# A decoder layer with product-key retrieval: another share of work between ScalarE, VectorE and TensorE, and other request times for weight tiles

**Trace summary.** How to read it: one execution, slowest core, us unless ns; L and a number is a source line. 1 busy time by engine, 2 the same in 40 slices (tenths; PEclk the granted TensorE clock), 3 DMA queues, 4 the chain that set the end, 5 groups by cost and what they waited for, 6 DMA issues and landing times.

```text
span 3479.4 us, 32347 instructions
## 1 busy us (share of the span) xinstructions
PE 2977.7 (86%) x8994; PEld 1677.8 (48%) x8994; DVE 2264.4 (65%) x4801; ACT 886.6 (25%) x1663; POOL 1765.5 (51%) x1595
## 2 busy tenths in 40 slices
PE   8999799999999899778778577777988898888897
PEld 7887444444444344334333233444555555555554
DVE  5555777666787668786677798674555555544555
ACT  4763121223333233121111115981000000100000
POOL 0000577777777777777456676444333343323431
PEclk9999899999999999988989789989999999999998
DMA  5222799999999999999777799779988888888885
GB/s 191 95 97 92 293 348 386 399 367 372 373 389 378 360 359 374 396 382 378 272 265 273 284 330 350 288 283 352 335 318 314 333 328 306 304 306 325 314 321 180
DMA packets 320097, 1079.44 MB, mean 310 GB/s; under 512 B 32320, under 2 KB 65088, under 8 KB 318912
## 3 DMA queue, kind: packets, MB, share of 16 engines
q0 software_dynamic: 221184, 805.40, 61.7%
q1 hardware_dynamic: 97456, 267.46, 20.9%
q10 hardware_dynamic: 1296, 4.72, 0.3%
HBM read 1052.29 MB, written 25.17 MB: 310 GB/s over the span
## 4 chain that ended last, share of the span: by engine, by line
PE 55%; DVE 15%; DMA 15%; issue 5%; ACT 3%; POOL 3%; DVEq 2%; ACTq 1%; SPq 0%; POOLq 0%
PE ps L1066 15%; DMA du<-u_t_dram 12%; PE ps L1100 10%; PE ps L1109 9%; PE ps L862 8%; PE ps L871 6%; DVE u_area L1538 6%; PE ps L965 3%; DMA v_rows<-peer_v_dram,id_now 2%; POOL v_rows L528 2%; ACT right L743 1%; PE ps L886 1%; DMA u_area<-peer_u_dram,id_now 1%; POOL u_area L518 1%; ACTq L745 1%
## 5 line engine op out<-in xcount | busy, mean ns | idle before, releaser
L528 POOL DMA_INDIRECT v_rows<-peer_v_dram,id_now x768 | 904.9, 1178 | 815.0 <-DVE acc L1563 438.4
L1066 PE MATMUL ps<-v_rows,diag 128*128 128x512 f32 x2080 | 967.7, 622 | 242.8 <-ACT diag L710 184.7
L518 POOL DMA_INDIRECT u_area<-peer_u_dram,id_now x768 | 831.8, 1083 | 307.2 <-issue 208.5
L1066 PEld LDWEIGHTS ps<-v_rows,diag 128*128 128x128 f32 x2080 | 408.3, 200 | 758.4 <-issue 517.0
L1538 DVE CUSTOM_DVE_ANT_0 u_area<-u_area,x_now 128x1024 f32<-128x1024 f32 x512 | 603.6, 1223 | 91.1 <-DMA u_area<-peer_u_dram,id_now 84.0
L1100 PE MATMUL ps<-v_area,du 128*128 128x256 f32 x2048 | 508.4, 405 | 162.3 <-DMA du<-u_t_dram 161.9
L1100 PEld LDWEIGHTS ps<-v_area,du 128*128 128x128 f32 x2048 | 410.7, 204 | 303.6 <-DMA du<-u_t_dram 214.6
L1563 DVE SCALAR_TENSOR_TENSOR acc<-v_rows,wact,acc 128x1024 f32<-128x1024 f32 x245 | 314.6, 1284 | 23.3 <-issue 1.6
L1538 DVE CUSTOM_DVE_ANT_0 u_area<-u_area,x_area 128x1024 f32<-128x1024 f32 x256 | 306.5, 1220 | 8.0 <-DMA u_area<-peer_u_dram,id_now 2.9
L536 POOL CAST id_now<-ids 128x16 uint32<-128x16 uint16 x48 | 26.5, 552 | 534.0 <-DVE ids L1475 533.9
L862 PE MATMUL ps<-x_area,w_area 128*128 128x512 f32 x640 | 279.9, 592 | 0.0
(11 more groups left out here) (215 smaller groups left out, 3118.4 us busy)
## 6 DMA issues: line engine op xcount, KB each, us to landing
du<-u_t_dram SPq DMA_DIRECT2D x128, 512.0 KB, 7.4
dv<-peer_v_dram SPq DMA_DIRECT2D x128, 512.0 KB, 5.9
w_area<-w_mix_dram SPq DMA_DIRECT2D x64, 512.0 KB, 6.6
w_area<-w_q_dram SPq DMA_DIRECT2D x32, 576.0 KB, 7.0
gate_scratch<-stage SPq DMA_DIRECT2D x8, 2048.0 KB, 10.3
u_area<-peer_u_dram,id_now POOLq DMA_INDIRECT x768, 7.8
v_rows<-peer_v_dram,id_now POOLq DMA_INDIRECT x768, 7.3
w_area<-w_gb_dram SPq DMA_DIRECT2D x16, 640.0 KB, 5.8
```

The costliest lines, as they stand in the source:

```text
L518: eng.indirect_dma_start(u_ring[s], None, peer_u, bass.IndirectOffsetOnAxis(ap=id_now[:, H // 2 % 2, k:k + 1], axis=0)).then_inc(u_in[s], 16)
L528: eng.indirect_dma_start(v_ring[s], None, peer_v, bass.IndirectOffsetOnAxis(ap=id_now[:, H // 2 % 2, k:k + 1], axis=0)).then_inc(v_in[s], 16)
L1066: mm = eng.matmul(ps[:, j, :], diag[:, s, :], v_ring[s][:, j * HALF:(j + 1) * HALF], start=False, stop=False, skip_group_check=True)
```

**Timings so far.**

- median of 3 runs: 3485.68 us (3475.15 to 3489.3)
- profiled execution, own time: 3481.64 us
- its span: 3479.4 us

**Task.**

```python
def peer(x, wq, sub_keys, u_tab, v_tab):
    ...
    q = (xt @ wq).reshape(t, PEER_HEADS, 2, D_HALF).astype(jnp.float32)
    scores = jnp.einsum('thpd,hpnd->thpn', q, sub_keys.astype(jnp.float32))
    s1, i1 = lax.top_k(scores[:, :, 0], TOPK)
    s2, i2 = lax.top_k(scores[:, :, 1], TOPK)
    cand_s = (s1[..., :, None] + s2[..., None, :]).reshape(t, PEER_HEADS, TOPK * TOPK)
    cand_i = (i1[..., :, None] * N_KEYS + i2[..., None, :]).reshape(t, PEER_HEADS, TOPK * TOPK)
    top_s, pos = lax.top_k(cand_s, TOPK)
    idx = jnp.take_along_axis(cand_i, pos, axis=-1)
    gate = jax.nn.softmax(top_s, axis=-1).astype(x.dtype)
    ...
    def block(args):
        xb, ib, gb = args
        u_sel = u_tab[ib]
        h = jnp.einsum('thkd,td->thk', u_sel, xb)
        act = jax.nn.gelu(h) * gb
        return jnp.einsum('thk,thkd->td', act, v_tab[ib])
```

**Change tried.** Several things are changed. The VectorE top keys of the second half run one sparse step later than the other engines' part of that phase, and their scores use four PSUM banks in place of two, so that ScalarE's copy and TensorE's scores wait for a product or a bank further back. The picks move one step later too. In the scatter, odd groups of eight tokens have their `right` one-hots made by VectorE in one comparison, even groups by ScalarE as before; `left` and `right` move to other memory, `stage` is laid out in runs of four keys. In ScalarE's program the copy of a finished block comes behind `phase` rather than ahead of it. The first four U tiles are requested during the scatter, and each later one as soon as the product four tiles back is done. And `by_vector` gives VectorE 1 of 8 rows for steps 2 to 15 and 3 of 8 for steps 18 to 47 (but the first two of each 16), where it was 0 and 2.

```diff
...
-PICKS = {51: (0,), 53: (1,), 55: (2,), 57: (3,), 59: (4,), 60: (5, 6), 61: (7, 8), 62: (9, 10),
-         63: (11, 12), 64: (13, 14), 65: (15,)}
+TOPK_LATER = {H + 1: [t - 1 for t in steps if 0 <= t - 1 < QT] for H, steps in A4_LATER.items()}
+PICKS = {52: (0,), 54: (1,), 56: (2,), 58: (3,), 60: (4, 5), 61: (6, 7), 62: (8, 9), 63: (10, 11),
+         64: (12, 13), 65: (14, 15)}
...
     if H >= 72:
         return RING
-    return 2 if 18 <= H < 48 and H % 16 >= 2 else 0
+    if H % 16 < 2 or H >= 48:
+        return 0
+    return 1 if H < 16 else 3
...
+        gates_at = -(-nc.sbuf_base // 32) * 32
...
         def over_late(name, shape, at):
-        left = [over_w(f"left{i}", [P, SPREAD, P], D * i) for i in range(2)]
-        right = [over_w(f"right{i}", [P, SPREAD, P], D * (2 + i)) for i in range(2)]
+        left = [t[:, :].rearrange("p (t n) -> p t n", n=P) for t in (x1_next, x1_now)]
+        right = [nc.alloc_sbuf_tensor_at("right0", [P, SPREAD, P], F32, offset=gates_at),
+                 over_w("right1", [P, SPREAD, P], 4 * D)]
-        stage = [over_late(f"stage{i}", [P, NKEY, STAGE], NKEY * STAGE * i) for i in range(2)]
+        stage = [over_late(f"stage{i}", [P, NKEY // 4, STAGE, 4], NKEY * STAGE * i) for i in range(2)]
-        dgt = [t[:, :].rearrange("p (k a t) -> p k a t", k=NSTAGE, a=4) for t in (x1_next, x1_now)]
+        dgt = [t[:, :].rearrange("p (t a) -> p t a", a=4) for t in (x1_next, x1_now)]
...
-        left_ready, right_ready, spread_mm, spread_ev = (
-            sem(n) for n in ("left_ready", "right_ready", "spread_mm", "spread_ev"))
+        left_ready, spread_mm, spread_ev = (sem(n) for n in ("left_ready", "spread_mm", "spread_ev"))
+        right_ready = [sem(f"right_ready{i}") for i in range(2)]
...
         def first_block_of(h, t):
+
+        def sc_bank(h, t):
+
+            return SC_BANK + t % (4 if h else 2)
         def x1_of(b):
...
+            def tile_u(i):
+
+                eng.dma_start(du[i % 4][:, :, :].rearrange("p k n -> p (k n)"), u_t[i]).then_inc(du_in[i % 4], 16)
+
             for k in range(NSTAGE):
-                eng.dma_start(g_d[k], stage[k % 2][:, :, :]).then_inc(g_written[k % 2], 16)
-            eng.wait_ge(spread_mm, NSPREAD)
+                eng.dma_start(g_d[k], stage[k % 2][:, :, :, :].rearrange("p g t a -> p (g t a)")
+                              ).then_inc(g_written[k % 2], 16)
+                if k == 0:
+                    eng.wait_ge(sc_mm, 2 * QT)
+                    for i in range(4):
+                        tile_u(i)
+            for k in range(2):
+                eng.wait_ge(g_written[k], 16 * NSTAGE // 2)
             for i in range(NKEY):
-                if i >= 4:
-                    eng.wait_ge(du_mm, i - 3)
-                eng.dma_start(du[i % 4][:, :, :].rearrange("p k n -> p (k n)"), u_t[i]).then_inc(du_in[i % 4], 16)
-                if i == 0:
-                    for k in range(2):
-                        eng.wait_ge(g_written[k], 16 * NSTAGE // 2)
-                    eng.wait_ge(seeded, BPH)
-                    eng.wait_ge(u_used, BPH * HEADS * TOPK)
                 if i % 4 == 0:
-                    if i >= 8:
-                        eng.wait_ge(da_ready, i - 4)
-                    eng.dma_start(dgt[i // 4 % 2].rearrange("p k a t -> p k (a t)"),
-                                  g_d[:, :, i:i + 4, :].rearrange("k p a t -> p k (a t)")
+                    eng.wait_ge(*((da_ready, i - 4) if i >= 8 else (spread_mm, NSPREAD)))
+                    eng.dma_start(dgt[i // 4 % 2].rearrange("p (k t) a -> p k (t a)", k=NSTAGE),
+                                  g_d[:, :, i * STAGE:(i + 4) * STAGE].rearrange("k p n -> p k n")
                 if i >= 4:
                     eng.wait_ge(dv_mm, i - 3)
                 eng.dma_start(dv[i % 4][:, :], peer_v[i * P:(i + 1) * P, :]).then_inc(dv_in[i % 4], 16)
+                if i + 4 < NKEY:
+                    eng.wait_ge(du_mm, i + 1)
+                    tile_u(i + 4)
...
                 if 0 <= t < QT:
                     eng.wait_ge(q_mm, QT * h + t + 1)
-                    eng.wait_ge(sc_ev, QT * h + t + 1)
+                    if h and t >= 2:
+                        eng.wait_ge(sc_mm, QT * h + t - 1)
+                    elif not h:
+                        eng.wait_ge(sc_ev, QT * h + t + 1)
...
-                               ).then_inc(right_ready, 1)
+                               ).then_inc(right_ready[q % 2], 1)
             def spread_out(q):
...
-                eng.activation(stage[k % 2][:, :, t:t + SPREAD].rearrange("p a t -> p t a"),
-                               ps[:, bank:bank + 2, :].rearrange("p b (t a) -> p (b t) a", a=NKEY),
+                eng.activation(stage[k % 2][:, :, t:t + SPREAD, :].rearrange("p g t a -> p t g a"),
+                               ps[:, bank:bank + 2, :].rearrange("p b (t g a) -> p (b t) g a", g=NKEY // 4, a=4),
             def tile_gelu(i):
...
                 for q in SPREADS.get(H, ()):
-                    spread_right(q)
+                    if q % 2 == 0:
+                        spread_right(q)
...
+                phase(H)
-                phase(H)
...
                 if 0 <= t < QT:
                     eng.wait_ge(q_ev, QT * h + t + 3)
-                    eng.wait_ge(sc_ev, QT * h + t + 1)
+                    eng.wait_ge(sc_ev, QT * h + t + (-1 if h else 1))
-                        mm = eng.matmul(ps[:, SC_BANK + t % 2, b * P:(b + 1) * P],
+                        mm = eng.matmul(ps[:, sc_bank(h, t), b * P:(b + 1) * P],
...
-                eng.wait_ge(right_ready, q + 1)
+                eng.wait_ge(right_ready[q % 2], q // 2 + 1)
...
-                best_keys([ps[:, SC_BANK + t % 2, b * P:(b + 1) * P] for b in blocks],
+                best_keys([ps[:, sc_bank(h, t), b * P:(b + 1) * P] for b in blocks],
...
+                if q % 2:
+                    eng.tensor_tensor(right[1][:, :, :], by_pick[:, blk, 1, t:t + SPREAD].unsqueeze(2).to_broadcast(cube),
+                                      count[:, :].unsqueeze(1).to_broadcast(cube), ALU.is_equal
+                                      ).then_inc(right_ready[1], 1)
...
                     eng.wait_ge(dv_mm, i - 3)
-                by_stage = lambda t: t.rearrange("p (k t) -> p k t", k=NSTAGE)
-                eng.tensor_tensor(by_stage(da[i % 4]), by_stage(dg[i % 4][:, :]), dgt[i // 4 % 2][:, :, i % 4, :],
-                                  ALU.mult).then_inc(da_ready, 1)
+                eng.tensor_tensor(da[i % 4], dg[i % 4][:, :], dgt[i // 4 % 2][:, :, i % 4], ALU.mult).then_inc(da_ready, 1)
             def dot(H, s):
...
-                for t in A4_LATER.get(H, ()):
-                    a4(1, t)
+                for t in TOPK_LATER.get(H, ()):
+                    top_keys(1, t)
...
-    g_d = nc.dram_tensor("gate_scratch", (NSTAGE, P, NKEY, STAGE), F32, kind="Internal").ap()
+    g_d = nc.dram_tensor("gate_scratch", (NSTAGE, P, NKEY * STAGE), F32, kind="Internal").ap()
```

**Forecast.** The prediction gave each stage its own limit (TensorE's waits, then DMA or clock; ScalarE in the scatter; DMA for V rows). Savings of 105, 20, 30, 35 and 20 us sum to 210 us, giving 3280 us, range 3205 to 3370 us.

**Effect.** Faster: a run takes 9.2% less time than it did.

The changed kernel takes 3164.83 us (median of 4 runs, 3161.16 to 3167.0) beside 3487.49 us of the kernel before (median of 4 runs): a ratio of 0.908, with a 95% interval from 0.9055 to 0.9104, so about 9% faster.

What follows compares the result with a forecast made beforehand.

Steps and rivals of the forecast that it cites:

- The sum by stages: Over the whole kernel: each stage has its own limit, so the savings are added stage by stage, 210 us in all.
- Dense stage: Dense stage: U tiles requested three pairs ahead remove most of TensorE's 162 us wait until DMA or clock limits; 105 us.
- Top keys one step later: Steps with top keys: VectorE's 52 us wait for scores and part of TensorE's 98 us for diagonals mostly go; 35 us.
- Scatter and start: Scatter and start of the dense stage: 30 us from ScalarE's lighter scatter work, 20 us from requesting first U tiles earlier.
- requesting the first U tiles during the scatter: Start of the dense stage: early requests take away most of the gap after 2352 us; 20 us.
- the scatter itself: Scatter: ScalarE sets the pace and loses half of `right`, 57 us; VectorE gains 20 us of comparisons; 30 us saved.
- 42 more V rows on VectorE: V-row steps: 72 us leave TensorE, but DMA is at 0.98 to 0.99, so only about 20 us come back.
- Gate tiles: Dense stage: gate tiles requested one product later, VectorE already waiting 98 us for one; a reason to count no more.

**Why the prediction was too small.**

The kernel became 323 us faster where about 206 us were forecast (3280 us from 3486). The main cause of the outcome is the order of U requests in the dense stage, where each tile is requested as soon as the product four tiles back is done and no longer at the head of its own turn: with the old order alone put back the kernel took 3367.8 us in place of 3164.8, and with that order alone in the kernel before it took 3276.7 in place of 3480.4, so it is worth 203 to 204 us either way. The second cause is the delay of the top keys, 79 us by undoing it. The sum by stages was the right form; two of its terms were about half of what they measured, and two were too large. The errors partly cancel, by luck: the two low terms miss about 147 us, the two high ones about 47 us.

**Dense stage: forecast 105 us, measured 207.** The forecast took the wait of 162 us for U tiles and cut it down, because DMA was busy 0.87 of the time and was expected to become the limit at the 0.98 of an earlier stage, where it moved 378 GB/s. That step failed in two ways. DMA did not become the limit: with the tiles requested early it moved 391 GB/s in the dense stage, its share showed as 1.02, and TensorE was busy for 873 of the stage's 876 us. (Nor do the forecast's own figures give 105 us: 1083 x 0.87 / 0.98 leaves 961 us, 122 less, and the same bytes at 378 GB/s, 1083 x 317 / 378, leave 908 us, 175 less.) The 317 GB/s of before were what the waiting TensorE asked for, not what DMA could give. And the wait was not the whole price of being late. In the kernel before, this tile (the view is TensorE's program in order of time) waited 7.78 us, and its sixteen products then took 6.03 us,

```profile
2544.53 6.03 PE L1100 MATMUL ps<-v_area,du 128*128 128x256 f32 x16 [7.78 <-DMA du<-u_t_dram]
```

while the granted clock of that stretch was 0.56 of full speed, and 1.00 in the stretch behind it:

```profile
2544.00:2550.00 6.00, 5.47 (x15) 4.47 (x16) 0.00 (x0) 0.00 (x0) 0.16 (x1) 0.56 0.44 153
2550.00:2575.00 25.00, 24.66 (x83) 15.36 (x81) 20.53 (x40) 4.32 (x7) 9.10 (x8) 1.00 0.62 218
```

A share of 1.0 is the 2.4 GHz level and 0.5 the 1.2 GHz level. Without a wait the sixteen products of a tile take 3.45 us. Over the whole stage TensorE's idle time fell from 156 to 3 us and its busy time from 927 to 873 us, 153 and 54 us, which is the whole gain of 207; 46 of the 54 us are U products, busy for 508 us before and 463 after. (The other 6 us of the 162 lie ahead of the first product.) The Trainium skill tells of these two levels too ("TensorE: Matmul & The Clock Gate", section "What's actually happening": the throttled clock is the default, and activity releases it); the trace of the kernel before agrees, with products of 379 ns and at most 796 ns.

**What lead is enough.** A pair is the products of one U tile and those of one V tile, 6.9 us together. The forecast reasoned with a lead of one pair against three. A lead above the median landing was not enough, and one above the longest was. With tiles requested one pair ahead the kernel took 203 us more than with the new order, with two (13.8 us) still 72 us, although the median tile then landed in 9.4 us; with three and a half (24 us), above the longest landing of 20.6 us, no U tile was waited for. Leads between 13.8 and 24 us were not run. Under the full load a median tile took longer to land than before (11.9 us beside 7.4), and it cost nothing.

**Top keys one step later: forecast 35 us, measured 79 to 82.** The mechanism was right: VectorE waited for scores that TensorE made within the same step. The size was read from too narrow a stretch: from 1780 to 2130 us that wait is 52 us, but over all the steps that have it, from 1632 to 1974 us, it is 96 us; and it was then discounted, although VectorE is on the chain of waits there (its dot products alone are 16.5% of it). The two engines took turns: TensorE waited 78 us in that stretch for diagonals that need VectorE's weights. With the delay VectorE's wait fell to 20 us, TensorE's to 7 us, the clock rose from 0.87 to 0.99, and every second step, 43 to 50 us long, became 27 to 33 us. TensorE's waits (total, times, longest) before and after:

```profile
PE ps L1066 <- ACT diag L710: 78.2, 6, 20.4
```

```profile
PE ps L1083 <- ACT diag L726: 7.4, 2, 4.8
```

The kernel after with the top keys at their old steps took 3243.4 us in place of 3164.8; with the new steps but two banks for the scores it took 3168.1 us, so the four banks were not the cause.

**Scatter and start: forecast 50 us, measured 23.** For requesting the first U tiles during the scatter 20 us were counted, as if TensorE had been idle since the store of gates at 2352.32 us. It was still adding up V rows until 2358.8, and its first wait for a U tile was this one of 6.38 us, which is gone:

```profile
2365.22 5.02 PE L1100 MATMUL ps<-v_area,du 128*128 128x256 f32 x15 [6.38 <-DMA du<-u_t_dram]
```

What begins at 2363.60 us is not the first wait but the transfer of the second tile, requested only after the store had landed at 2362.5; TensorE waited another 11.2 us for it. That wait is gone too, but it lies in the dense stage and is counted there, and with the new order of requests alone in the kernel before it was gone as well. For the scatter itself 30 us were counted. ScalarE's work fell from 198 to 115 us as expected, 56 us of it from the one-hots and 30 from the copy to `stage`, but the stretch lost only about 16 us beside the start: VectorE, busy 168 of 210 us, TensorE and ScalarE now wait for one another in turn (31 us of VectorE for TensorE, 34 us of ScalarE for TensorE, 38 us of TensorE for ScalarE's diagonals). Which of the two, the one-hots on VectorE or the copy's layout, gave those 16 us was not run apart.

**42 more V rows on VectorE: forecast 20 us, measured nothing.** With the old share alone put back the kernel took 3163.6 us beside 3164.8 (the stretch from the first dot products to step 50 took 1228 us there, 1237 with the new share and 1244 in the kernel before; with the new share and two banks for the scores it took 1244 too, so the few microseconds between the traces are no gain of the share). TensorE did lose work, 53 us in the stretch from 500 to 1500 us, but DMA is at 0.99 to 1.00 with either share and moves 383 to 385 GB/s, and TensorE's waits for gathered V rows grew there from 21 to 61 us. The forecast's reading that DMA is the limit there fits this, and should have made the term zero; a run with less for DMA to move was not made, so shown is only that TensorE's work on V rows is not the limit.

**Gate tiles.** The forecast counted less for the dense stage because the gate tiles are requested one product later. VectorE's waits for them did grow, from 158 to 214 us (to 244 us with the new order of requests alone, but to 153 us with the new layout and the old order, so it is the order that makes them longer), and its product with the gates from 425 to 618 ns; neither reached the chain, since the dense stage runs at TensorE's pace with VectorE busy 587 of 876 us.

**What to carry to other kernels.**

A wait for a prefetched tile is best priced by what the engine would take for the stage without it, about 876 us here, and not by the wait alone: the clock that falls in the wait is paid for in the work behind it, and a DMA share below 1 in a stage full of waits says what was asked of DMA, not what it can give. Choose the lead of a request by the longest landing in the trace rather than the median: 13.8 us was too little here beside a median of 9.4, and 24 us was enough beside a longest of 20.6. Where two engines need each other's results within one step, take the wait over every step that has it, and try to use the results one step later before adding buffers: the delay with two banks did here what it did with four.

**What was not expected of the hardware.**

The copy of 128 x 1024 elements by ScalarE took 1950 ns where each element was written 32 elements from the last, and 1015 ns where four in a row, 16 bytes, are written together. VectorE's product of 128 x 256 elements took 425 ns with runs of 32 and 618 ns where one operand is read at every fourth element, 16 bytes apart. The Trainium skill says of SBUF that accesses to the same 16-byte line run at full rate and each step to a new line pays ("SBUF — State Buffer", section "Door 1: The DMA port swizzle"); both numbers agree in their direction. For VectorE's product the layout decides: with the new order of requests and the old layout it took 420 to 422 ns, with the old order and the new layout 619 to 621 ns. The layout of ScalarE's copy was not run apart from the rest of the scatter.

DMA's mean busy share was 1.02 at 391 GB/s in the dense stage, above the 0.98 (at 378 GB/s) that the forecast took as full.
